# A chunked delta rule on eight cores: keys times state ahead of the product with the inverse

## The chip, the cores and the metric

The kernel runs on all eight cores of one Trainium2 chip, in two dies of four cores. The time is the device time of the slowest core, in microseconds (us); lower is better. Each core has a tensor engine (TensorE, PE in the rows; PEld is its weight load), a vector engine (VectorE, DVE), a scalar engine (ScalarE, ACT), a general one (GpSimd, POOL) and an engine that issues DMAs (SP). Each engine works through its own queue in order, and engines wait for each other by semaphores.

## The reference

One layer of a hybrid decoder for a prompt of 1024 tokens and eight sample tokens: an input projection, three groups of heads side by side (a convolution group, a gated delta rule, an attention with forgetting), an output projection and a feed-forward block. The change concerns the delta rule of the prompt, which for six heads of 64 features goes through the tokens in chunks, with a state S (64 x 64 per head) that runs from chunk to chunk:

```python
lower = where(strict, (kb @ k.T) * decay, 0)          # kb = k * beta
tmat  = inverse(lower + I)
u = tmat @ (v * beta)
w = tmat @ (kb * exp(gcum))
# from chunk to chunk
v_new = u - w @ S
o     = (q * exp(g)) @ S + qk @ v_new
S     = S * exp(g_last) + (k * exp(g_last - g)).T @ v_new
```

`v_new` is `tmat @ (v * beta) - tmat @ (kb * exp(gcum)) @ S`, so the inverse can also be applied once, to `v * beta - beta * exp(gcum) * (k @ S)`.

## The kernel before

Core n computes the prompt's tokens up to its own block of 128, so that the cores need nothing of each other; all run the same program, the shorter prompts padded with zeros in front. The program is a row of phases, each closed by a barrier of all engines: load and normalise, project and convolve, `delta_rule`, `attend`, and `mix_and_feed`.

`delta_rule` uses chunks of 128 tokens, eight of them (`NC`). The inverse of a chunk is built in six levels, and each level is a product on TensorE (`lower_times_t`, L1479, L1484, L1490), a copy with a change of sign on ScalarE (`copy_x`), a second product (`next_t`, L1502, L1510, L1513, L1517) and, on VectorE, taking the wanted blocks out (`take_level` L1358, `take_quads`, `take_half` L1375) and turning them (`turn_t` L1381). Because these steps wait for each other, four chunks are in work at once: round q starts chunk q (`new`: `gram`, `new_lower`, the first level's input from `turn_first`), does levels 1 to 3 of chunk q-1 (`lo`), levels 4 to 6 of chunk q-2 (`hi`) and the state's update of chunk q-3 (`done`). There are eleven rounds, 0 to 10; rounds 3 to 7 have all four. The order of each engine's instructions within a round is written out by hand, one list for each engine.

The steps that the change touches, in the order of a round:
- `turn_rows(hi)` (TensorE, L1550) turns keys and values into two PSUM banks `stage`; `scale_rows(hi)` (VectorE) makes `vb` = values times beta (L1421), `ke` = keys times beta times the decay (L1422) and `kd` (L1425).
- `from_state(done)` (TensorE, L1575): minus w times the state, into the PSUM banks `update` and `out`; `new_values(done)` (VectorE, L1388) adds u; `from_values(done)` (TensorE, L1590) makes the state's sums; `new_state(done)` (VectorE, L1397) adds them to the state.
- `values_and_keys(hi)` (TensorE): u by the inverse and `vb` (L1560), w by `ke` and the inverse (L1564). Both wait for `take_half(hi)`. ScalarE copies them out (`copy_u` L1240, `copy_w` L1246).

The end of TensorE's and of VectorE's round reads:

```python
# TensorE                          # VectorE
lower_times_t(lo, 3)               scale_rows(hi)
lower_times_t(hi, 6)               take_level(lo, 3); turn_t(lo, 3)
next_t(lo, 3)                      new_values(done)
from_state(done)                   take_half(hi)
next_t(hi, 6)                      turn_first(new)
from_values(done)                  new_state(done)
values_and_keys(hi)
```

In the last round the queries' product with the state (L1584) and `from_values`' second half (L1596) give the output; ScalarE copies it out (L1271). In round 7 VectorE also does `new_products` (L1414), and `turn_rows` waits for it.

Of the kernel before, what the change touches and what calls it, by code (L numbers as in the profile page):

```python
# [1138 lines left out]
def delta_rule(nc, m):  # L1139
# [9 lines left out]
    with Phase(nc) as ctx:  # L1149
# [12 lines left out]
        ke, vb, u, v_new = [put(n, of_rows) for n in ("ke", "vb", "u", "v_new")]  # L1162
        qd = far("qd", of_features)
        neg_w = far("neg_w", of_features)
# [21 lines left out]
                 "ws_done", "s_done", "o_done", "q_exp_done", "decay_done", "u_copied", "w_copied", "o_copied",  # L1186
                 "beta_decayed", "lt_done", "qk_done", "ke_done", "kd_done", "vb_done", "v_new_done", "s_added",
                 "first_masked", "tt_init")
        (state_zero, keep_ready, qd_ready, diff_added, gram_done, q_gram_done, rows_done, uw_done, ws_done, s_done,
         o_done, q_exp_done, decay_done, u_copied, w_copied, o_copied,  # L1190
         beta_decayed, lt_done, qk_done, ke_done, kd_done, vb_done, v_new_done, s_added,
         first_masked, tt_init) = semaphores(nc, ctx, *["dl_" + n for n in names])
# [13 lines left out]
        with nc.Block() as block:  # L1206
# [10 lines left out]
            def _(act):  # L1217
# [18 lines left out]
                def copy_u(c):  # L1236
                    act.wait_ge(uw_done, 2 * c + 1)
                    if c > 0:
                        act.wait_ge(v_new_done, c)
                    act.copy(u[:], by_rows(stage[0])).then_inc(u_copied, 1)  # L1240

                def copy_w(c):
                    act.wait_ge(uw_done, 2 * c + 2)
                    if c > 0:
                        act.wait_ge(ws_done, c)
                    act.mul(neg_w[:], wide(stage[1]), -1.0).then_inc(w_copied, 1)  # L1246

                for new, lo, hi, done in rounds():
# [18 lines left out]
                    if hi is not None:  # L1267
                        copy_u(hi)
                        copy_w(hi)
# [4 lines left out]
            def _(pool):  # L1274
# [12 lines left out]
                def first_t(c):  # L1287
                    turned = tt[c % 3][:, 1]
                    pool.wait_ge(lt_done, c + 1)
                    if c >= 3:  # L1290
                        pool.wait_ge(uw_done, 2 * (c - 2))
# [32 lines left out]
            def _(dve):  # L1324
# [58 lines left out]
                def new_values(c):  # L1383
                    dve.wait_ge(ws_done, c + 1)
                    dve.wait_ge(u_copied, c + 1)
                    if c > 0:
                        dve.wait_ge(s_done, c)
                    dve.tensor_tensor(v_new[:].rearrange("p (e i) d -> p e (i d)", e=2),  # L1388
                                      u[:].rearrange("p (e i) d -> p e (i d)", e=2), ps[:, update:out + 1, 0:PAIRS * HD],
                                      ALU.add).then_inc(v_new_done, 1)  # L1390

# [25 lines left out]
                def scale_rows(c):  # L1417
                    dve.wait_ge(rows_done, c + 1)
                    if c > 0:
                        dve.wait_ge(uw_done, 2 * c)  # L1420
                    dve.tensor_tensor(split(vb), turned(1), over_d(m.beta[:, c]), ALU.mult).then_inc(vb_done, 1)  # L1421
                    dve.tensor_tensor(split(ke), turned(0), over_d(m.beta_exp[:, c]), ALU.mult).then_inc(ke_done, 1)  # L1422
                    if c >= 2:
                        dve.wait_ge(s_done, c - 1)
                    dve.tensor_tensor(split(kd[c % 2]), turned(0), over_d(m.exps[:, 1, c]), ALU.mult).then_inc(kd_done, 1)  # L1425

                for new, lo, hi, done in rounds():
# [6 lines left out]
                    if hi is not None:  # L1434
                        turn_t(hi, 4)
                    if new == 0:
# [24 lines left out]
                    if done is not None:  # L1461
                        new_state(done)

            @block.tensor
            def _(pe):
# [55 lines left out]
                def gram(c):  # L1521
                    if c >= 3:
                        pe.wait_ge(u_copied, c - 2)
                        pe.wait_ge(w_copied, c - 2)
# [16 lines left out]
                def turn_rows(c):  # L1541
# [3 lines left out]
                    if c > 0:  # L1545
                        pe.wait_ge(u_copied, c)
                        pe.wait_ge(w_copied, c)
# [5 lines left out]
                def values_and_keys(c):  # L1553
                    pe.wait_ge(vb_done, c + 1)
                    pe.wait_ge(ke_done, c + 1)
                    pe.wait_ge(kd_done, c + 1)
                    for part in range(2):
                        pe.wait_ge(t_added[c % 2], of_level(c, LEVELS, part))
                        for h in heads_of(part):
                            last = pe.matmul(by_rows(stage[0])[:, h], tt[c % 3][:, 1, h], vb[:, h], start=True, stop=True)  # L1560
                    last.then_inc(uw_done, 1)
                    for h in by_pairs:
                        e, i = where(h)
                        last = pe.matmul(wide(stage[1])[e, i], ke[:, h], tt[c % 3][:, 1, h], start=True, stop=True)  # L1564
                    last.then_inc(uw_done, 1)

                def from_state(c):
                    pe.wait_ge(w_copied, c + 1)
                    if c > 0:
                        pe.wait_ge(s_added, c)  # L1570
                    else:
                        pe.wait_ge(state_zero, 1)
                    for h in by_pairs:
                        e, i = where(h)
                        last = pe.matmul(ps[:, (update, out)[h // PAIRS], i * HD:(i + 1) * HD], neg_w[e, i], m.state[e, i],  # L1575
                                         start=True, stop=True)
                    last.then_inc(ws_done, 1)
                    if c < LAST:
                        return
                    pe.wait_ge(qd_ready, 1)  # L1580
                    pe.wait_ge(v_new_done, NC)
# [886 lines left out]
```

## Time and profile before

| what | us |
|---|---|
| median of three runs | 677.53 |
| lowest and highest of them | 676.43, 680.29 |
| profiled execution, its own time | 680.77 |
| span of its slowest core (core 1) | 679.0 |
| TensorE busy in that span | 619.0 (91%) |
| VectorE busy | 299.5 (44%) |
| GpSimd busy, ScalarE busy | 176.0, 175.4 |

The profiled execution is one more run of the same program, read by the hardware profiler. The span goes from the first to the last instruction of a core. Busy time is the time in which an engine has an instruction in work; a TensorE that is busy isn't therefore at its peak. The "granted clock" is the share of TensorE's full speed (2.4 GHz) that it was given; it has two levels here, 1.00 and 0.50, and in the last phase 0.81 as well.

### The profile page before, as it was taken

Reading aid. Unit: us, or ns where it says so; the run is one execution under the profiler, and the core shown is the slowest. Engines: PE = TensorE matmul, PEld = TensorE weight load, DVE = VectorE, ACT = ScalarE, POOL = GpSimd, SP = SyncE. Lnnn points to the kernel's source line nnn. Section 1 sums busy time; section 2 is a strip of 40 time slices with the busy share of each in tenths; the row PEclk is TensorE's granted clock in tenths of the full one; section 3 lists DMA queues with packets and bytes.
Section 4 is the critical chain, followed back from the end, with each engine's and each line's share of the span. In section 5 each row is a group of like instructions: output and inputs, shape, how many; then the busy total and the mean of one; then the engine's idle time right before and its main releaser. Section 6 shows DMA issues by size and latency. Waiting matters only on the chain. (4 is left out here: it accounts for less than half of the span.)

```text
span 679.0 us, 11872 instructions; the slowest of 8 cores (661.6 to 679.0 us)
## 1 busy us (share of the span) xinstructions
PE 619.0 (91%) x4962; PEld 578.3 (85%) x4962; DVE 299.5 (44%) x679; ACT 175.4 (26%) x323; POOL 176.0 (26%) x135
## 2 busy tenths in 40 slices
PE   2999999999979996899999989877989999999994
PEld 2897799999969984888999989735789899999994
DVE  3862346465572225558766757415420610101113
ACT  4642523221342241332332332113301200000002
POOL 0520783121133415545544430028000000000000
PEclk9999856999989997889999999667958988888997
DMA  8560242121123134322230000047009999998000
GB/s 219 166 173 0 61 118 65 32 63 32 32 68 90 35 106 90 99 80 91 80 90 14 14 13 2 1 126 249 16 2 255 315 303 303 301 296 303 1 1 32
DMA packets 61278, 73.61 MB, mean 108 GB/s; under 512 B 5155, under 2 KB 51888, under 8 KB 61221
## 3 DMA queue, kind: packets, MB, share of 16 engines
q1 hardware_dynamic: 58651, 68.27, 34.2%
q0 software_dynamic: 2272, 4.09, 2.5%
q8 instruction: 40, 0.66, 0.4%
q10 hardware_dynamic: 302, 0.49, 0.2%
q14 instruction: 13, 0.11, 0.1%
HBM read 71.58 MB, written 1.33 MB: 107 GB/s over the span
## 5 line engine op out<-in xcount | busy, mean ns | idle before, releaser
L813 PE MATMUL pc_main<-h_hi,in_whi 128*128 128x342 f32 (+1 forms) x320 | 83.9, 335 | 3.4 <-DVE full L995 3.4
L2138 PE MATMUL mf_ps<-mf_h,st_raw 128*128 128x129 f32 x672 | 86.5, 296 | 0.0
L2138 PEld LDWEIGHTS mf_ps<-mf_h,st_raw 128*128 128x128 f32 x672 | 85.6, 212 | 0.0
L674 POOL TENSOR_TENSOR in_wlo<-in_raw,in_whi 128x1024 fp32r<-128x1024 f32 x21 | 49.9, 2378 | 131.1 <-ACT in_whi L826 131.1
L813 PE MATMUL pc_main<-h_lo,in_whi 128*128 128x342 f32 (+1 forms) x320 | 82.0, 329 | 0.0
L813 PE MATMUL pc_main<-h_hi,in_wlo 128*128 128x342 f32 (+1 forms) x320 | 81.8, 329 | 0.0
L813 PEld LDWEIGHTS pc_main<-h_hi,in_whi 128*128 128x128 f32 x320 | 63.2, 214 | 4.1 <-issue 3.7
L813 PEld LDWEIGHTS pc_main<-h_lo,in_whi 128*128 128x128 f32 x320 | 63.9, 214 | 0.2 <-issue 0.2
L813 PEld LDWEIGHTS pc_main<-h_hi,in_wlo 128*128 128x128 f32 x320 | 63.7, 213 | 0.0
L1479 PE MATMUL dl_ps<-df_tt,dl_lt 128*128 128x128 f32 x384 | 53.2, 296 | 8.5 <-DVE df_tt L1350 8.5
L1358 DVE COPY_PREDICATED df_tt<-c_levels,dl_ps 128x384 f32<-128x384 int32 x64 | 37.9, 592 | 52.1 <-PE dl_ps L1502 48.8
L1479 PEld LDWEIGHTS dl_ps<-df_tt,dl_lt 128*128 128x128 f32 x384 | 49.2, 207 | 11.8 <-DVE df_tt L1350 9.5
L1230 ACT ACTIVATE dl_x<-dl_ps 128x384 f32<-128x384 f32 x64 | 31.4, 491 | 76.4 <-PE dl_ps L1479 76.4
L1502 PE MATMUL dl_ps<-dl_x,df_tt 128*128 128x128 f32 x384 | 49.5, 283 | 0.0
L1502 PEld LDWEIGHTS dl_ps<-dl_x,df_tt 128*128 128x128 f32 x384 | 45.7, 195 | 1.1
L2126 PE MATMUL mf_ps<-mf_hid,st_raw 128*128 128x129 f32 x352 | 45.2, 293 | 0.0
L2126 PEld LDWEIGHTS mf_ps<-mf_hid,st_raw 128*128 128x128 f32 x352 | 44.3, 209 | 0.0
L2299 DVE TENSOR_TENSOR mf_gated<-mf_ps,mf_chain 128x258 f32<-128x258 f32 x11 | 4.7, 427 | 69.1 <-PE mf_ps L2138 69.1
L1381 DVE STREAM_TRANSPOSE df_tt<-df_tt 128x384 f32<-128x384 f32 x64 | 32.1, 547 | 0.2
L826 ACT CAST in_whi<-in_raw 128x1024 fp32r<-128x1024 f32 x21 | 21.9, 1046 | 32.9 <-PE pc_main L813 31.5
L490 PE MATMUL ps_rows<-wv_hi,h_hi 128*128 128x402 f32 (+1 forms) x72 | 26.7, 370 | 3.8 <-DVE h_lo L432 3.7
L2229 ACT ACTIVATE mf_gated<-mf_gated 128x258 f32<-128x258 f32 x11 | 4.6, 419 | 95.4 <-DVE mf_gated L2299 95.4
(425 smaller groups left out, 967.6 us busy)
## 6 DMA issues: line engine op xcount, KB each, us to landing
in_raw<-in_w_in SPq DMA_DIRECT2D x22, 512.0 KB, 3.8
st_raw<-in_w_gate SPq DMA_DIRECT2D x11, 1024.0 KB, 15.4
st_raw<-in_w_up SPq DMA_DIRECT2D x11, 1024.0 KB, 16.6
st_raw<-in_w_down SPq DMA_DIRECT2D x11, 1024.0 KB, 14.0
d_rows<-delta_rows SPq DMA_DIRECT2D x8, 768.0 KB, 6.6
ld_x<-in_x_rows SPq DMA_DIRECT2D x8, 512.0 KB, 6.6
st_raw<-in_w_out SPq DMA_DIRECT2D x4, 1024.0 KB, 9.8
bias<-c_rows SPq DMA_DIRECT2D x6, 512.0 KB, 7.3
```

The lines of the kernel that those rows point to most:

```text
L490: last = pe.matmul(ps[0:n, c % 4, 0:NV], a, b[:, k], start=(k == 0 and i == 0), stop=(k == KD - 1 and i == 2))
L674: pool.tensor_tensor(ring.lo[s % ring.RAW][:], ring.raw[s % ring.RAW][:], ring.hi[s % ring.HIGH][:].bitcast(F32), ALU.subtract).then_inc(w ...
L813: last = pe.matmul(main[s % 2][:, g, 0:width], a[s % len(a)][:, k], c[:, k, cols], start=(k == 0 and n == 0), stop=(k == KD - 1 and n == 2))
L826: act.copy(ring.hi[s % ring.HIGH][:], ring.raw[s % ring.RAW][:]).then_inc(w_hi, 1)
L1230: act.mul(x[s][:, part_of(part)], of_slot(s, part), -1.0).then_inc(x_copied[s], 1)
L1358: dve.copy_predicated(tt[c % 3][:, 0, part_of(part)], chosen(lv), of_slot(s, part)).then_inc(t_added[s], 1)
L1381: dve.transpose(flat(c, 1, part), flat(c, 0, part)).then_inc(t_turned[c % 2], 1)
L1479: last = pe.matmul(of_slot(s, part)[:, n], low[:, h], t[:, 0, h], start=True, stop=True)
L1502: last = pe.matmul(of_slot(s, part)[:, n], t[:, 1, h], by[:, h], start=True, stop=True)
L2126: mm = pe.matmul(of_tile(f), st.raw[n][:, k - first, f * P:(f + 1) * P], moving[:, k, 0:TOK], start=(k == 0 and f % 3 == 0), stop=(k == la ...
L2138: mm = pe.matmul(ps[:, bank, f * TOK:(f + 1) * TOK], st.raw[n][:, k, f * P:(f + 1) * P], h2[:, k], start=(k == 0), stop=(k == KD - 1))
L2299: dve.tensor_tensor(gated[g % 2][:], of_pair(gate_bank(g)), over_pair(chains[1][:, 1]), ALU.mult).then_inc(gate_scaled, 1)
```

## The change

The delta rule takes the inverse once per chunk. TensorE multiplies the untouched keys of a chunk with the state (`keys_times_state`), VectorE scales this by beta times the decay (`from_keys`) and subtracts it from `vb` (`left`), and TensorE applies the inverse to the difference; the result is `v_new` itself, copied out by ScalarE. The product that made w, its copy, `ke` and the addition `new_values` go. As `v_new` of a chunk is now made at the end of its `hi` round, the state's update (`from_values`, `new_state`) stands near the beginning of the following round, and `keys_times_state` behind `turn_rows`. In the round of the last chunk the queries' product with the state comes ahead of the product with the inverse.

```diff
@@ ScalarE
-                def copy_u(c):
-                    act.wait_ge(uw_done, 2 * c + 1)
+                def copy_values(c):
+                    act.wait_ge(uw_done, c + 1)
                     if c > 0:
-                        act.wait_ge(v_new_done, c)
-                    act.copy(u[:], by_rows(stage[0])).then_inc(u_copied, 1)
-
-                def copy_w(c):
...
-                    act.mul(neg_w[:], wide(stage[1]), -1.0).then_inc(w_copied, 1)
+                        act.wait_ge(s_done, c)
+                    act.copy(v_new[:], by_rows(stage[0])).then_inc(v_new_done, 1)
@@ VectorE
-                def new_values(c):
...
                 def scale_rows(c):
                     dve.wait_ge(rows_done, c + 1)
                     if c > 0:
-                        dve.wait_ge(uw_done, 2 * c)
+                        dve.wait_ge(left_done, c)
                     dve.tensor_tensor(split(vb), turned(1), over_d(m.beta[:, c]), ALU.mult).then_inc(vb_done, 1)
-                    dve.tensor_tensor(split(ke), turned(0), over_d(m.beta_exp[:, c]), ALU.mult).then_inc(ke_done, 1)
...
+                def leave_values(c):
+
+                    dve.wait_ge(ws_done, c + 1)
+                    dve.tensor_tensor(split(from_keys), ps[:, update:out + 1, 0:PAIRS * HD].rearrange(
+                        "p e (i d) -> p e i d", i=PAIRS), over_d(m.beta_exp[:, c]), ALU.mult).then_inc(scaled, 1)
+                    dve.wait_ge(scaled, c + 1)
+                    dve.wait_ge(vb_done, c + 1)
+                    if c > 0:
+                        dve.wait_ge(uw_done, c)
+                    dve.tensor_tensor(left[:], vb[:], from_keys[:], ALU.subtract).then_inc(left_done, 1)
@@ order on VectorE
                     if hi is not None:
                         turn_t(hi, 4)
+                    if done is not None:
+                        new_state(done)
...
                     if hi is not None:
                         scale_rows(hi)
+                        leave_values(hi)
...
-                    if done is not None:
-                        new_values(done)
...
-                    if done is not None:
-                        new_state(done)
@@ TensorE
-                def values_and_keys(c):
-                    pe.wait_ge(vb_done, c + 1)
-                    pe.wait_ge(ke_done, c + 1)
+                def values(c):
+                    pe.wait_ge(left_done, c + 1)
                     pe.wait_ge(kd_done, c + 1)
...
-                            last = pe.matmul(by_rows(stage[0])[:, h], tt[c % 3][:, 1, h], vb[:, h], start=True, stop=True)
+                            last = pe.matmul(by_rows(stage[0])[:, h], tt[c % 3][:, 1, h], left[:, h], start=True, stop=True)
                     last.then_inc(uw_done, 1)
-                    for h in by_pairs:
-                        e, i = where(h)
-                        last = pe.matmul(wide(stage[1])[e, i], ke[:, h], tt[c % 3][:, 1, h], start=True, stop=True)
-                    last.then_inc(uw_done, 1)
-
-                def from_state(c):
-                    pe.wait_ge(w_copied, c + 1)
+
+                def keys_times_state(c):
                     if c > 0:
                         pe.wait_ge(s_added, c)
+                        pe.wait_ge(scaled, c)
...
-                        last = pe.matmul(ps[:, (update, out)[h // PAIRS], i * HD:(i + 1) * HD], neg_w[e, i], m.state[e, i],
-                                         start=True, stop=True)
+                        last = pe.matmul(ps[:, (update, out)[h // PAIRS], i * HD:(i + 1) * HD], m.full[e, T_KB + i, tokens(c)],
+                                         m.state[e, i], start=True, stop=True)
...
+                def queries_times_state():
                     pe.wait_ge(qd_ready, 1)
-                    pe.wait_ge(v_new_done, NC)
+                    pe.wait_ge(scaled, NC)
...
@@ order on TensorE
                     if hi is not None:
                         lower_times_t(hi, 4)
+                    if done is not None:
+                        from_values(done)
...
                     if hi is not None:
                         turn_rows(hi)
+                        keys_times_state(hi)
...
-                    if done is not None:
-                        from_state(done)
                     if hi is not None:
                         next_t(hi, 6)
-                    if done is not None:
-                        from_values(done)
+                    if hi == LAST:
+                        queries_times_state()
                     if hi is not None:
-                        values_and_keys(hi)
+                        values(hi)
```

## Rows read from the trace of the kernel before

**Rows 1.** Spans and mean granted TensorE clock of the cores: the slowest.
```profile
core 1: 679.0 us, clock 0.889
```

**Rows 2.** Core 1, busy time by stretch: full rounds; clock stands ahead of the DMA columns.
```profile
340.00:360.00 20.00, 19.62 (x250) 18.21 (x248) 14.42 (x33) 6.45 (x13) 9.76 (x6) 1.00 0.28 78
```

**Rows 3.** Timeline of TensorE, core 1, rounds 5 and 6: start, us, instructions, [idle before].
```profile
341.52 2.94 PE L1479 MATMUL dl_ps<-df_tt,dl_lt 128*128 128x128 f32 x24
...
356.54 0.89 PE L1575 MATMUL dl_ps<-c_state,df_neg_w 64*128 64x64 f32 x12
...
357.35 0.91 PE L1517 MATMUL dl_ps<-df_tt,dl_x 64*64 64x64 f32 x12
...
358.64 0.57 PE L1590 MATMUL dl_ps<-dl_v_new,dl_kd 128*64 128x64 f32 x12 [0.38 <-DVE dl_v_new L1388]
...
359.19 1.52 PE L1560 MATMUL dl_ps<-dl_vb,df_tt 128*128 128x64 f32 x12
...
360.64 0.88 PE L1564 MATMUL dl_ps<-df_tt,dl_ke 128*64 128x128 f32 x12
...
361.45 2.94 PE L1479 MATMUL dl_ps<-df_tt,dl_lt 128*128 128x128 f32 x24
```

**Rows 4.** Timeline of VectorE, core 1, the same rounds.
```profile
350.95 1.26 DVE L1358 COPY_PREDICATED df_tt<-c_levels,dl_ps 128x384 f32<-128x384 int32 x2 [0.43 <-PE dl_ps L1502]
...
355.36 0.55 DVE L1425 TENSOR_TENSOR dl_kd<-dl_ps,c_exps 128x384 f32<-128x384 f32 x1
...
355.97 1.27 DVE L1358 COPY_PREDICATED df_tt<-c_levels,dl_ps 128x384 f32<-128x384 int32 x2
...
358.07 0.52 DVE L1388 TENSOR_TENSOR dl_v_new<-dl_u,dl_ps 128x384 f32<-128x384 f32 x1
...
358.51 0.53 DVE L1375 COPY df_tt<-dl_ps 64x384 f32<-64x384 f32 x1
...
359.92 0.61 DVE L1397 SCALAR_TENSOR_TENSOR c_state<-c_state,c_totals,dl_ps 128x64 f32<-128x64 f32 x3
...
365.10 2.60 DVE L1358 COPY_PREDICATED df_tt<-c_levels,dl_ps 128x384 f32<-128x384 int32 x4 [4.57 <-PE dl_ps L1502]
```

**Rows 5.** Timeline of TensorE, core 1: end of round 2, start of 3, round 7.
```profile
297.83 1.52 PE L1560 MATMUL dl_ps<-dl_vb,df_tt 128*128 128x64 f32 x12 [1.28 <-DVE df_tt L1375]
...
300.10 4.51 PE L1479 MATMUL dl_ps<-df_tt,dl_lt 128*128 128x128 f32 x24
...
394.33 0.85 PE L1550 MATMUL dl_ps<-c_ident,full 128*128 128x128 f32 x6 [1.52 <-issue]
```

**Rows 6.** Busy time and clock: cores 1 and 5 after round 2, core 7 in round 7.
```profile
300.00:310.00 10.00, 10.00 (x99) 9.54 (x96) 4.44 (x9) 3.94 (x8) 1.82 (x1) 0.83 0.02 9
...
300.00:310.00 10.00, 10.00 (x143) 9.43 (x142) 7.64 (x16) 3.09 (x8) 4.78 (x3) 1.00 0.41 56
...
390.00:400.00 10.00, 8.48 (x77) 7.84 (x78) 6.60 (x15) 2.51 (x5) 3.22 (x4) 0.83 0.01 2
```

**Rows 7.** Timeline, core 1, rounds 9 and 10, all engines.
```profile
433.50 0.91 PE L1590 MATMUL dl_ps<-dl_v_new,dl_kd 128*64 128x64 f32 x12
...
434.37 2.79 PE L1560 MATMUL dl_ps<-dl_vb,df_tt 128*128 128x64 f32 x12
...
437.10 1.55 PE L1564 MATMUL dl_ps<-df_tt,dl_ke 128*64 128x128 f32 x12
...
437.20 0.48 ACT L1240 COPY dl_u<-dl_ps 128x384 f32<-128x384 f32 x1 [5.99 <-PE dl_ps L1560]
...
438.69 0.49 ACT L1246 ACTIVATE df_neg_w<-dl_ps 128x384 f32<-128x384 f32 x1 [1.01 <-PE dl_ps L1564]
...
439.24 1.55 PE L1575 MATMUL dl_ps<-c_state,df_neg_w 64*128 64x64 f32 x12 [0.59 <-ACT df_neg_w L1246]
...
441.53 2.00 PE L1584 MATMUL dl_ps<-df_qd,c_state 64*64 64x128 f32 x12 [0.75 <-DVE dl_v_new L1388]
...
443.46 0.91 PE L1590 MATMUL dl_ps<-dl_v_new,dl_kd 128*64 128x64 f32 x12
```

More of the change, by code:

```diff
@@ L1161, in delta_rule @@
         kd = [put(f"kd{n}", of_rows) for n in range(2)]
-        ke, vb, u, v_new = [put(n, of_rows) for n in ("ke", "vb", "u", "v_new")]
+        vb, from_keys, left, v_new = [put(n, of_rows) for n in ("vb", "from_keys", "left", "v_new")]
         qd = far("qd", of_features)
-        neg_w = far("neg_w", of_features)
         rows = m.rows
@@ L1185, in delta_rule @@
         names = ("state_zero", "keep_ready", "qd_ready", "diff_added", "gram_done", "q_gram_done", "rows_done", "uw_done",
[L1186 to L1192, printed above, removed]
+                 "ws_done", "s_done", "o_done", "q_exp_done", "decay_done", "o_copied", "beta_decayed", "lt_done", "qk_done",
+                 "kd_done", "vb_done", "scaled", "left_done", "v_new_done", "s_added", "first_masked", "tt_init")
+        (state_zero, keep_ready, qd_ready, diff_added, gram_done, q_gram_done, rows_done, uw_done,
+         ws_done, s_done, o_done, q_exp_done, decay_done, o_copied, beta_decayed, lt_done, qk_done,
+         kd_done, vb_done, scaled, left_done, v_new_done, s_added, first_masked, tt_init) = semaphores(
+             nc, ctx, *["dl_" + n for n in names])
         slot_names = ("x_done", "tt_done", "x_copied", "t_added", "t_turned")
@@ L1267, in _ @@
                     if hi is not None:
-                        copy_u(hi)
-                        copy_w(hi)
+                        copy_values(hi)
                 act.wait_ge(o_done, 1)
@@ L1290, in first_t @@
                     if c >= 3:
-                        pool.wait_ge(uw_done, 2 * (c - 2))
+                        pool.wait_ge(uw_done, c - 2)
                     pool.tensor_tensor(turned, lt[c % 3][:], over_h(m.levels[:, 0]), ALU.mult).then_inc(first_masked, 1)
@@ L1381, in turn_t @@
                         dve.transpose(flat(c, 1, part), flat(c, 0, part)).then_inc(t_turned[c % 2], 1)
-                def new_values(c):
[L1384 to L1390, printed above, removed]
                 def new_state(c):
@@ L1522, in gram @@
                     if c >= 3:
-                        pe.wait_ge(u_copied, c - 2)
-                        pe.wait_ge(w_copied, c - 2)
+                        pe.wait_ge(v_new_done, c - 2)
                     elif c >= 1:
@@ L1545, in turn_rows @@
                     if c > 0:
-                        pe.wait_ge(u_copied, c)
-                        pe.wait_ge(w_copied, c)
+                        pe.wait_ge(v_new_done, c)
                     for bank, t in zip(stage, (T_KB, T_VB)):
@@ L1587, in from_values @@
                     pe.wait_ge(v_new_done, c + 1)
+                    pe.wait_ge(scaled, c + 1)
                     for h in by_pairs:
```

5 lines of the change are left out of this document (removed).

## The prediction

> **What bounds the kernel now.** I read the spans and clocks of the cores first. The profiled execution took 680.77 us; its slowest core spans 679.0 us at a mean granted clock of 0.889 [rows 1], so 1.77 us lie around the span. It stands 3.24 us above the median of the runs shown, 677.53 us. The sum below is made as a difference inside this execution and then set against the median.
>
> The kernel is a row of phases with a barrier of all engines behind each, and the diff touches one of them, `delta_rule`. Whatever that phase ends earlier, the end moves by. Its full rounds are nearly full for TensorE: 19.62 of 20.00 us busy, clock 1.00, VectorE 14.42 us [rows 2]. That doesn't yet say which of the two ends last, so I read the two queues of one round against each other [rows 3, 4]. A round lasts 19.93 us (341.52 to 361.45). At its start VectorE is idle for 4.57 us until `next_t` delivers: there TensorE sets the pace. Late in the round it is the other way: TensorE waits 0.38 us for `new_values` before `from_values`, and the copy of `take_half` ends at 359.04 (358.51 + 0.53), just ahead of the 359.19 at which `values_and_keys` starts. So the loop of a round is: TensorE from `values_and_keys` to `next_t`, VectorE from there to `take_half`, back to TensorE. Only work on that loop counts; an engine's total doesn't.
>
> **The change, part by part, in a full round (rounds 3 to 6 and, without `new`, 8: five of them).**
> - The product of keys with the inverse goes: 360.64 to 361.45, **-0.81 us**, on the loop, as the next round's first matmuls stand behind it [rows 3]. Its ScalarE copy goes too; that lies beside TensorE's work in a full round and is worth nothing there.
> - `from_values` moves behind `lower_times_t(hi, 4)`, ahead of `next_t(lo, 1)`. It takes 0.55 us (358.64 to 359.19), and that is where VectorE waits 4.57 us for TensorE, so it is **+0.55 us** on the loop [rows 3, 4]. Its inputs aren't late: the single ScalarE copy takes 0.48 us and TensorE has 24 matmuls (2.94 us) to do first [rows 3, 7].
> - `keys_times_state` has `from_state`'s shape and so its price, 0.81 us (356.54 to 357.35). It moves ahead of `lower_times_t(lo, 3)` and makes `next_t(lo, 3)` that much later. VectorE takes that result at 355.97, right behind the product `kd` that ends at 355.91 [rows 4]: the two engines meet there with nothing to spare. On VectorE's side `from_keys` and `left` (two ops) take the place of `ke` ahead of this point. Each is like `kd` or `v_new` in size (0.55 and 0.52 us); with `left` waiting for `from_keys` of its own engine the side grows by some 0.6 us. TensorE's side grows by 0.81 us, less what it was early. I take +0.75. Behind it `new_values` goes, 0.44 us (358.07 to 358.51). `take_half`, and with it the product with the inverse, comes 0.31 us later: **+0.31 us**.
> - `new_state` (0.61 us) moves from the end of VectorE's round, where 4.57 us of idle time hid it, ahead of `new_lower`. There 0.43 us of idle time ahead of 350.95 covers most of it [rows 4]; the 0.18 us left over are inside the time by which VectorE waits for the later `next_t(lo, 3)`. Zero; without that cover 0.18 us a round.
>
> Sum of a full round: -0.81 + 0.55 + 0.31 = **+0.05 us**, five rounds +0.25. Bounds: with VectorE's 0.6 in place of 0.75 it is -0.10, with 0.81 and the uncovered 0.18 it is +0.29; -0.5 to +1.5 us for five. Round 2, which has no `done` yet, has neither `from_values` nor `new_values`: -0.81 + 0.75 = -0.06. In round 7 `turn_rows` waits for `new_products` (1.52 us [rows 5]), so the 0.18 of `new_state` passes through and the 0.81 of `keys_times_state` isn't met by VectorE's own growth: -0.81 + 0.55 + 0.18 + 0.81 - 0.44 = +0.3. Together **+0.5 us**.
>
> **The last chunk.** Behind its product with the inverse nothing else is left to hide work, at half clock [rows 7]. Before, 9.09 us pass from the start of that product (434.37) to `from_values` (443.46): the product 2.73 us, keys product at 437.10, copy of w at 438.69, `from_state` at 439.24, `new_values`, the queries' product at 441.53, 1.93 us. Afterwards the product (2.73) is followed by one copy (0.48 and some 0.17 of hand-over on both sides) and `from_values`: 3.38 us, **-5.7 us**. Against that, round 9 takes in the queries' product, 1.93 us, ahead of the product, and gives `from_values` (433.50 to 434.37, 0.87) away: +1.06. Its `from_values` comes early, between 0 and +0.55, as `next_t(hi, 4)` alone is left there and waits for ScalarE's copies too: +0.3. `keys_times_state` moves from behind `lower_times_t(hi, 6)` to ahead of it, into a time when that waits for VectorE anyway: between 0 and its 0.81 at full clock are saved, taken as -0.35. Sum **-4.7 us**; the ends give -4.1 and -5.45, and I widen them by some 0.3 for hand-overs to -3.8 and -5.7.
>
> Without the clock the change gives -4.7 + 0.5 = **-4.2 us**.
>
> **The clock.** With `from_state` and `from_values` gone from in front of the product with the inverse, TensorE has nothing there while VectorE works on: 0.38 + 0.55 + 0.31 = **1.24 us idle in one piece** in every round from 2 to 8, seven of them. The trace shows such a gap: in round 2 TensorE waits 1.28 us at this very place, and the granted clock then falls from 2.4 to 1.2 GHz: the 24 matmuls that open round 3 take 4.51 us in place of 2.94, **+1.57 us** [rows 3, 5]. With 0.38 us idle the clock stays at 1.00 in this core's full rounds [rows 2]. A gap doesn't always do it: after 1.28 us it fell on five of the eight cores (0 to 4, as the row of core 1; 5 to 7 held, as that of core 5), after the 1.52 us of round 7 on two (6 and 7, as the row of core 7) [rows 6]. Seven falls in sixteen gaps; seven gaps of 1.24 us would have 1.75 falls at the lower of the two rates and 4.4 at the higher. I take 2.5, nearer the lower, as the gap is a little shorter and dense matmuls instead of the keys product's half-width ones now follow it. The slowest core has one such fall already (round 2), so 1.5 are new: **+2.4 us**; bounds 0 and six (+9.4).
>
> The Trainium skill ("TensorE: Matmul & The Clock Gate", section "A second HAM failure mode: psum-queue depth-cycling") tells of a kernel whose TensorE idles for short times between groups of matmuls so often that the clock swings between its levels, and speaks against this change. By that rule every one of the seven gaps would cost; by the rows some do. The fall in round 2 agrees with it, the six cores that held after 1.52 us don't.
>
> **Sum:** -4.2 + 2.4 = -1.8 us: 679.0 in the profiled execution's terms, **675.7 us** against the median of 677.53.
>
> **Rivals.**
> 1. *The clock holds* (no new fall). For it: six of eight cores held after 1.52 us. Against: five of eight fell after 1.28. -4.2 us, 673.3. Chance 0.25.
> 2. *The clock falls in nearly every round.* The place is the wait for `take_half`; the price 1.57 us each; with five new falls (+7.9) the tail's gain is gone and the kernel slower by more than 0.5%; with all six -4.2 + 9.4 = +5.2, 682.7. For it: the same place fell on five cores. Against: rounds with a bigger gap held. Chance 0.12. (The section of the Trainium skill named above would lead here.)
> 3. *The change does little*: VectorE's queue, not TensorE, sets the later half, `from_keys` and `left` cost 0.55 each with a full hand-over, and the round grows by 0.45: seven rounds +3.1 in place of +0.5, with the 1.5 falls -4.7 + 3.1 + 2.4 = +0.8, 678.3. For it: the two engines tie at 355.97. Against: VectorE gives `new_values` up in the same half. Chance 0.16.
>
> **How the numbers follow.** The forecast, one or two new falls, has 0.47; its own range is 674 to 677.5. The range of 672.0 to 680.5 takes in rivals 1 and 3 and leaves out rival 2 and a tail at its best bound. Half a per cent, 3.4 us, is about what a measurement of this kernel tells from no change. Faster by more: rival 1 and a part of the forecast (one fall, tail at -5.7), 0.33. Slower by more: rival 2 and a little, 0.14. Within: 0.53.
>
> **What would show it.** In the profile after: full rounds of 19.9 to 20.1 us where the clock holds; a wait of TensorE of about 1.2 us ahead of the one product with the inverse; VectorE's idle time at a round's start up from 4.57 to some 4.9 us (4.57 + 0.61 of `new_state` - 0.31 + 0.05); `from_values` of the last chunk some 3.4 us behind the start of its product; and after the gaps, two or three stretches at 0.50 in the rounds. The prediction is wrong if the gap is much shorter than 1 us or much longer than 1.5, if the clock falls never or always, or if the tail gives under 3.8 us.

## The result, and the profile after

The changed kernel takes 693.82 us in the median of five runs (687.65 to 695.56), the kernel before 680.29 beside it: a ratio of 1.017, 95% interval 1.0115 to 1.0224. It is slower, and lies outside the range of the prediction. On another chip, in twelve runs, it took 680.67 against 669.90 and the ratio was 1.0096 (1.0037 to 1.0154). Ratios leave out the runs in which one die is over 1% longer than the other at a lower clock, or that take over 1.5% more than the kernel's fastest; medians don't, and as only four of the twelve runs of the changed kernel are kept there, its median is 1.6% above and its ratio 1.0%.

First the cores of the profiled execution (691.38 us): span and mean granted clock.

```profile
core 2: 672.6 us, clock 0.899
core 3: 689.6 us, clock 0.875
```

The eight spans lie between 672.6 and 689.6, and the time is that of the slowest, core 3. Next, the span cut at the first `gram`, the eighth `gram`, the first matmul of `attend` and of `mix_and_feed`: busy time by stretch, the clock behind the bracketed counts. The kernel before on its slowest core, 1:

```profile
253.90:387.00 133.10, 121.81 (x1360) 111.60 (x1360) 87.32 (x177) 40.67 (x79) 68.91 (x43) 0.95 0.25 71
...
387.00:451.30 64.30, 57.49 (x661) 49.86 (x660) 33.73 (x76) 14.07 (x31) 8.65 (x11) 0.83 0.05 12
...
451.30:507.40 56.10, 46.33 (x270) 36.71 (x270) 24.60 (x49) 15.20 (x30) 17.08 (x14) 0.71 0.36 110
...
507.40:679.00 171.60, 162.09 (x1255) 158.43 (x1255) 31.20 (x81) 16.61 (x38) 0.00 (x0) 0.86 0.68 209
```

After, on core 3:

```profile
253.50:399.50 146.00, 129.86 (x1322) 119.49 (x1322) 90.27 (x178) 38.23 (x74) 70.42 (x43) 0.88 0.29 65
...
399.50:464.70 65.20, 57.21 (x600) 49.92 (x598) 33.03 (x76) 12.58 (x28) 8.16 (x10) 0.78 0.05 14
...
464.70:521.30 56.60, 45.99 (x271) 36.90 (x270) 25.09 (x50) 15.19 (x30) 17.09 (x14) 0.71 0.31 106
...
521.30:689.60 168.30, 158.81 (x1255) 154.51 (x1255) 31.29 (x81) 16.61 (x38) 0.00 (x0) 0.88 0.68 213
```

The stretch of the rounds is 12.9 us longer (133.1 to 146.0), and its clock goes from 0.95 to 0.88. The stretch behind it, with the last chunk that was to give the gain, is 0.9 longer. Of the rest, `attend` adds 0.5, and the end, which the change doesn't touch, gives 3.3 back (it takes 160.7 to 171.6 us on the eight cores before, 166.1 to 168.4 after). So the loss is in the rounds. There are two kinds of them. One in which the clock holds (core 2; start, us, instructions, idle before):

```profile
357.86 0.89 PE L1559 MATMUL dl_ps<-c_state,full 64*128 64x64 f32 x12
...
361.05 1.60 PE L1493 MATMUL dl_ps<-dl_x,df_tt 128*128 128x128 f32 x12
...
364.78 1.52 PE L1548 MATMUL dl_ps<-dl_left,df_tt 128*128 128x64 f32 x12 [1.29 <-DVE df_tt L1366]
...
366.14 2.90 PE L1470 MATMUL dl_ps<-df_tt,dl_lt 128*128 128x128 f32 x24
...
368.97 0.57 PE L1575 MATMUL dl_ps<-dl_v_new,dl_kd 128*64 128x64 f32 x12
...
369.47 2.94 PE L1493 MATMUL dl_ps<-dl_x,df_tt 128*128 128x128 f32 x24
```

VectorE in the same round:

```profile
354.57 0.62 DVE L1379 SCALAR_TENSOR_TENSOR c_state<-c_state,c_totals,dl_ps 128x64 f32<-128x64 f32 x3
...
360.40 0.55 DVE L1411 TENSOR_TENSOR dl_from_keys<-dl_ps,c_beta_exp 128x384 f32<-128x384 f32 x1
...
360.98 0.81 DVE L1417 TENSOR_TENSOR dl_left<-dl_vb,dl_from_keys 128x384 f32<-128x384 f32 x1
...
362.02 1.27 DVE L1349 COPY_PREDICATED df_tt<-c_levels,dl_ps 128x384 f32<-128x384 int32 x2 [0.24 <-PE dl_ps L1493]
...
364.12 0.51 DVE L1366 COPY df_tt<-dl_ps 64x384 f32<-64x384 f32 x1
...
370.44 2.60 DVE L1349 COPY_PREDICATED df_tt<-c_levels,dl_ps 128x384 f32<-128x384 int32 x4 [4.86 <-PE dl_ps L1493]
```

`keys_times_state` (L1559) stands ahead of the first products of levels 3 and 6, `from_values` (L1575) between `lower_times_t(hi, 4)` (366.14) and `next_t(lo, 1)` (369.47), and TensorE waits 1.29 us for `take_half` (L1366) ahead of `values` (L1548), where it waited 0.38 for `new_values` before [rows 3]. This round lasts 20.22 us, from one `gram` to the next, against 19.93 before. The other kind, on core 3:

```profile
334.02 0.94 PE L1520 MATMUL dl_ps<-full 64*128 64x128 f32 x12
...
346.68 2.38 PE L1548 MATMUL dl_ps<-dl_left,df_tt 128*128 128x64 f32 x12 [1.28 <-DVE df_tt L1366]
...
348.86 5.34 PE L1470 MATMUL dl_ps<-df_tt,dl_lt 128*128 128x128 f32 x24
...
357.50 0.71 PE L1520 MATMUL dl_ps<-full 64*128 64x128 f32 x8
...
334.00:357.50 23.50, 22.22 (x236) 20.78 (x235) 14.65 (x32) 5.95 (x12) 9.98 (x6) 0.85 0.27 66
```

The wait is the same 1.28 us, but the clock falls to the lower level behind it: the 24 matmuls of L1470 take 5.34 us in place of 2.90, the round 23.48 (334.02 to 357.50), and its mean clock is 0.85 (last row). On all cores long rounds last 21.85 or 23.47 us and a few more: **a fall costs 1.63 or 3.25 us, where 1.57 was taken**. From the fourth to the eighth `gram` (32 rounds on eight cores) the clock falls in 15 after and in 2 before. In four of the 15 TensorE also stands for 0.42 to 1.67 us in the middle of `next_t`, for which the trace names no releaser; the other eleven have the wait of 1.28 us alone. Core 3 has three in a row there and one in the round ahead: 24.29, 24.05, 23.47, 21.85, 20.22 us.

The round ahead, between the third and the fourth `gram`, is a case of its own. VectorE, GpSimd and TensorE, core 0:

```profile
296.20 0.55 DVE L1411 TENSOR_TENSOR dl_from_keys<-dl_ps,c_beta_exp 128x384 f32<-128x384 f32 x1
...
296.79 2.14 DVE L1417 TENSOR_TENSOR dl_left<-dl_vb,dl_from_keys 128x384 f32<-128x384 f32 x1
...
295.14 1.48 POOL L1273 TENSOR_TENSOR df_decay<-c_keep,c_cums 128x768 f32<-128x768 f32 x1
296.70 1.81 POOL L1276 TENSOR_TENSOR df_decay<-df_decay,d_rows 128x768 f32<-128x768 f32 x1
...
298.39 0.91 PE L1508 MATMUL dl_ps<-df_tt,dl_x 64*64 64x64 f32 x12
...
301.39 1.74 PE L1548 MATMUL dl_ps<-dl_left,df_tt 128*128 128x64 f32 x12 [2.10 <-DVE df_tt L1366]
```

The subtraction `left` (L1417) takes 2.14 us in place of 0.55. It ends just after an instruction of GpSimd that began 0.09 us ahead of it (296.70 + 1.81 = 298.51; 296.79 + 2.14 = 298.93). So `take_half` is late, TensorE waits 2.10 us, and the clock fell here on all eight cores (22.6 to 24.3 us, against 19.46 and, with a fall, 21.05 before). In later rounds `left` takes 0.81, where it meets the end of another instruction of GpSimd. The Trainium skill ("SBUF — State Buffer", section "Who interferes with whom") says that a VectorE instruction with two inputs in SBUF and a GpSimd instruction that reads SBUF exclude each other, and that the one which started first keeps the other waiting. The rows agree: `from_keys`, with one input in PSUM, keeps its 0.55 us while GpSimd's instruction of 295.14 to 296.62 runs.

The last chunk on core 3:

```profile
453.52 2.82 PE L1548 MATMUL dl_ps<-dl_left,df_tt 128*128 128x64 f32 x12
...
456.37 0.48 ACT L1238 COPY dl_v_new<-dl_ps 128x384 f32<-128x384 f32 x1 [5.78 <-PE dl_ps L1548]
...
456.90 0.91 PE L1575 MATMUL dl_ps<-dl_v_new,dl_kd 128*64 128x64 f32 x12 [0.57 <-ACT dl_v_new L1238]
```

From the start of its product to `from_values` 3.38 us pass (453.52 to 456.90), against 9.09 before [rows 7]. From the eighth `gram` to the phase's end it is 56.5 to 58.1 us on seven cores and 65.2 on core 3, against 62.4 to 65.4 before.

### The profile page after: what moved, and what is told of

It reads as the page before. It is cut to its first block and busy times, and to the rows that moved or that the text cites. A ratio compares the mean times of both kernels' runs of the same rounds, so it can differ in the third digit from the quotient of the medians.

```text
span 689.6 us, 11656 instructions; the slowest of 8 cores (672.6 to 689.6 us)
## 1 busy us (share of the span) xinstructions
PE 622.9 (90%) x4866; PEld 582.4 (84%) x4866; DVE 302.5 (44%) x679; ACT 171.4 (25%) x315; POOL 177.0 (26%) x135
## 3 DMA queue, kind: packets, MB, share of 16 engines
HBM read 71.58 MB, written 1.33 MB: 106 GB/s over the span
## 5 line engine op out<-in xcount | busy, mean ns | idle before, releaser
L2124 PE MATMUL mf_ps<-mf_h,st_raw 128*128 128x129 f32 x672 | 83.7, 290 | 0.0
L2124 PEld LDWEIGHTS mf_ps<-mf_h,st_raw 128*128 128x128 f32 x672 | 82.9, 206 | 0.0
L1470 PE MATMUL dl_ps<-df_tt,dl_lt 128*128 128x128 f32 x384 | 62.6, 330 | 8.5 <-DVE df_tt L1341 8.5
L1470 PEld LDWEIGHTS dl_ps<-df_tt,dl_lt 128*128 128x128 f32 x384 | 58.2, 239 | 11.0 <-DVE df_tt L1341 9.5
L813 PEld LDWEIGHTS pc_main<-h_hi,in_wlo 128*128 128x128 f32 x320 | 63.9, 214 | 0.0
L1493 PE MATMUL dl_ps<-dl_x,df_tt 128*128 128x128 f32 x384 | 50.9, 286 | 0.4 <-issue 0.4
L1493 PEld LDWEIGHTS dl_ps<-dl_x,df_tt 128*128 128x128 f32 x384 | 46.3, 197 | 2.0 <-issue 0.5
L2112 PE MATMUL mf_ps<-mf_hid,st_raw 128*128 128x129 f32 x352 | 43.8, 287 | 0.0
L2112 PEld LDWEIGHTS mf_ps<-mf_hid,st_raw 128*128 128x128 f32 x352 | 42.9, 203 | 0.0
```

Of the source, the lines that this page charges most:

```text
L813: last = pe.matmul(main[s % 2][:, g, 0:width], a[s % len(a)][:, k], c[:, k, cols], start=(k == 0 and n == 0), stop=(k == KD - 1 and n == 2))
L1470: last = pe.matmul(of_slot(s, part)[:, n], low[:, h], t[:, 0, h], start=True, stop=True)
L1493: last = pe.matmul(of_slot(s, part)[:, n], t[:, 1, h], by[:, h], start=True, stop=True)
L2112: mm = pe.matmul(of_tile(f), st.raw[n][:, k - first, f * P:(f + 1) * P], moving[:, k, 0:TOK], start=(k == 0 and f % 3 == 0), stop=(k == la ...
L2124: mm = pe.matmul(ps[:, bank, f * TOK:(f + 1) * TOK], st.raw[n][:, k, f * P:(f + 1) * P], h2[:, k], start=(k == 0), stop=(k == KD - 1))
```

## The experiments

The kernels ran in three groups, each beside the kernel before on one chip (medians of 669.64, 669.90 and 669.35 us); the times expected for the first kernels start from the 680 us of the first chip. No computation is left out in any; where matmuls or a product are added, nobody reads their result. "Rounds with a fall" are counted among the 32 rounds between the fourth and the eighth `gram`, in one profiled run of each kernel.

| kernel | median us | ratio to before | round, clock held | rounds with a fall |
|---|---|---|---|---|
| changed | 680.67 | 1.0096 (1.0037 to 1.0154) | 20.22 | 19 |
| with five matmuls in the gap | 673.04 | 1.0014 (0.9977 to 1.0051) | 20.22 | 2 |
| with two | 678.68 | none | 20.22 | 1 |
| before, with an idle time | 686.03 | 1.0265 (1.0176 to 1.0353) | 20.66 | 24 |
| `left` from PSUM | 673.43 | 1.0028 (0.9989 to 1.0066) | 20.22 | 16 |
| first product moved into the gap | 657.55 | 0.9789 (0.9740 to 0.9838) | 18.89 | 0 |
| before, product moved | 662.24 | 0.9889 (0.9851 to 0.9927) | 19.82 | 2 |
| both: product moved, `left` from PSUM | 652.72 | 0.9751 (0.9708 to 0.9795) | 18.89 | 0 |

**The gap filled.** Five constant matmuls stand where TensorE waits:

```diff
@@ TensorE, ahead of the queries and of values(hi)
+                    if hi is not None and lo is not None:
+                        pe.wait_ge(kd_done, hi + 1)
+                        for _ in range(5):
+                            pe.matmul(ps[:, stage[1], W:512], m.ones[:], m.levels[:, 0], start=True, stop=True)
```

> The changed kernel with five matmuls of constants (128 columns, into unused columns of a bank) in the wait of TensorE ahead of the product with the inverse; no result depends on them. Theory A (the lost time is the clock: the 1.28 us wait in one piece sets off falls to 1.2 GHz): no stretch at 0.50 from round 3 to 8 on any core, every full round 20.2 to 20.4 us, 673 to 678 us. Theory B (the rounds themselves are longer, by VectorE's queue, the sharing of memory with GpSimd and the moved products, and the clock is a bystander): 688 us or more, as in the changed kernel.

The profiled run took 664.99 us; none of the 32 rounds had a fall. On core 2, the filler (L1623; a matmul leaves two rows, so five are x10) ends where `values` begins:

```profile
362.66 0.91 PE L1508 MATMUL dl_ps<-df_tt,dl_x 64*64 64x64 f32 x12
...
363.50 1.38 PE L1623 MATMUL dl_ps<-c_levels,c_ones 128*128 128x128 f32 x10
...
364.85 1.52 PE L1548 MATMUL dl_ps<-dl_left,df_tt 128*128 128x64 f32 x12
```

The other four runs lie between 674.27 and 722.63 us, so both kernels were timed again side by side:

> The changed kernel itself once more, beside the two edited forms of it, so that the three stand against one run of the kernel before. Theory (falls of the granted clock make the loss): on a chip where the kernel before takes about 669 us it takes 676 to 690, with rounds of 20.2 us where the clock holds and 21.8 or more where it falls, and cores that differ from each other by over 8 us. Rival (the moved instructions make the loss, the clock is a by-product): every core the same, rounds of 20.2 us everywhere and a loss of under 2 us.

The changed kernel took 680.67 us, with 19 falls; its eight spans differ by 18 us (663.0 to 681.4).

> The changed kernel with five constant matmuls in the gap, timed in more rounds. Theory (the falls cost the difference): rounds of 20.2 us on every core, 662 to 667 us, 0.3 to 1% under the kernel before and 2 to 4% under the changed kernel of the same chip. Rival (the falls are only half of the loss): within 1% of the changed kernel.

673.04 us, 1.1% under the changed kernel and level with the kernel before; the two falls left stand behind a stall of another kind, 1.8 and 3.1 us in the middle of `next_t` (L1493), for which the trace names no releaser. From the first `gram` to `attend`, the core that takes longest needs 211.2 and 214.9 us in the two profiles of the changed kernel, 198.9 in this one and 199.2 in the kernel before: there the falls make the loss. The whole time follows only in part: 662 to 667 us, 2 to 4% under the changed kernel, were expected, and 1.1% is nearer to the rival (within 1%). Part of what is missing shows in the stretch with the last chunk, core 2 and core 1 of the first filled run, from the eighth `gram` to `attend`:

```profile
392.70:452.40 59.70, 54.27 (x620) 47.47 (x620) 32.94 (x75) 12.60 (x28) 8.19 (x10) 0.86 0.03 11
...
384.10:437.50 53.40, 47.91 (x621) 42.57 (x620) 32.98 (x76) 12.60 (x28) 7.57 (x9) 1.00 0.04 8
```

With the clock held (1.00) that stretch takes 53.4 us, at a mean clock of 0.86 59.7, and in the profiled run of the longer comparison up to 63.5, where the changed kernel has 56.5 to 58.1 on most cores of its first profile. So what the rounds win is partly lost there again; why the clock is lower there wasn't tested. On one core more is lost in `attend`, which the change doesn't touch: the slowest core of the longer comparison's profile, core 1, has no fall in the rounds, but takes 66.3 us there at a clock of 0.60, where the other seven take 53.7 to 56.7.

**A shorter gap.** The same with `range(2)`:

> The changed kernel with two constant matmuls in place of five ahead of the product with the inverse. Five take 1.38 us and close the gap of 1.28; two should take about 0.55, so that TensorE waits some 0.75 us in one piece. If the number of falls goes with the length of the gap, some cores still fall, in fewer rounds than the changed kernel: 5 to 15 us of half clock per core in the rounds, 668 to 680 us. If only a gap as long as 1.28 us matters, none falls and the time is that with five, some 665. If any repeated wait there does it, as many fall as in the changed kernel, 676 to 690.

```profile
361.96 0.71 PE L1623 MATMUL dl_ps<-c_levels,c_ones 128*128 128x128 f32 x4
...
363.31 1.52 PE L1548 MATMUL dl_ps<-dl_left,df_tt 128*128 128x64 f32 x12 [0.64 <-DVE df_tt L1366]
```

The wait left is 0.64 us (core 2). It makes one fall in 32 rounds, behind another stall of 1.06 us; so repeated waits of 0.64 hold here, and the same waits of 1.28 don't. Round 2 still waits 1.45 us in this kernel, and the clock falls there on all eight cores; the rounds behind hold all the same, so a fall in round 2 doesn't bring on the later ones. Its time isn't settled: five runs lie between 667.56 and 694.06 us, and the slowest core of the profiled one (678.68), core 1, again takes 66.2 us in `attend`.

**The idle time alone.** The kernel before gets one unused product of 640 numbers a partition on VectorE ahead of `new_values`, so that `from_values` has to wait; nothing else is added (but a tile `spare`) or moved:

```diff
@@ VectorE, kernel before, ahead of new_values(done)
+                    if done is not None and lo is not None:
+                        dve.tensor_tensor(spare[:], m.levels[:], m.levels[:], ALU.mult)
```

> The kernel before with one VectorE instruction on constants (640 elements) ahead of new_values in rounds 3 to 8, its result unused, so that TensorE waits about 1.1 us in one piece ahead of from_values in place of 0.38. Theory A: rounds of 20.7 us where the clock holds and 1.6 or 3.3 us more where it falls, falls in two to five of the six rounds on the slowest core: 688 to 697 us. Theory B: 0.75 us for each of six rounds, clock at 1.00 in the rounds: 682 to 686 us.

686.03 us, 2.65% slower. The wait of `from_values` (L1593 there) on cores 1 and 2, in one fence because the kernel is one:

```profile
341.72 0.80 PE L1593 MATMUL dl_ps<-dl_v_new,dl_kd 128*64 128x64 f32 x12 [1.11 <-DVE dl_v_new L1389]
...
346.69 3.90 PE L1482 MATMUL dl_ps<-df_tt,dl_lt 128*128 128x128 f32 x24
...
340.30 0.57 PE L1593 MATMUL dl_ps<-dl_v_new,dl_kd 128*64 128x64 f32 x12 [1.12 <-DVE dl_v_new L1389]
...
343.11 2.94 PE L1482 MATMUL dl_ps<-df_tt,dl_lt 128*128 128x128 f32 x24
```

The clock of cores 1 and 2 from 310 to 390 us:

```profile
310.00:390.00 80.00, 75.54 (x855) 69.86 (x854) 53.66 (x114) 20.79 (x42) 36.49 (x23) 0.87 0.28 57
...
310.00:390.00 80.00, 75.53 (x958) 70.14 (x952) 57.83 (x123) 25.14 (x51) 38.62 (x24) 1.00 0.29 61
```

The wait is 1.11 and 1.12 us, yet core 2 and core 3 keep 1.00 in every one of the four rounds (20.66 us), and the other six fall in every one (23.70 to 24.25; 0.87). So the idle time makes the falls without any of the change's other edits, and here a core falls in all four rounds or in none.

**One operand in PSUM.**

```diff
@@ VectorE, leave_values
-                    dve.tensor_tensor(split(from_keys), ps[:, update:out + 1, 0:PAIRS * HD].rearrange(
-                        "p e (i d) -> p e i d", i=PAIRS), over_d(m.beta_exp[:, c]), ALU.mult).then_inc(scaled, 1)
+                    keys = ps[:, update:out + 1, 0:PAIRS * HD].rearrange("p e (i d) -> p e i d", i=PAIRS)
+                    dve.tensor_tensor(keys, keys, over_d(m.beta_exp[:, c]), ALU.mult).then_inc(scaled, 1)
...
-                    dve.tensor_tensor(left[:], vb[:], from_keys[:], ALU.subtract).then_inc(left_done, 1)
+                    dve.tensor_tensor(split(left), split(vb), keys, ALU.subtract).then_inc(left_done, 1)
@@ TensorE, three waits for scaled become waits for left_done
```

> The changed kernel with the scaled product of keys and state left in PSUM, so that the subtraction behind it reads one operand from SBUF and one from PSUM in place of two from SBUF. In round 2 of the changed kernel that subtraction takes 2.14 us beside an instruction of GpSimd, against 0.56 alone, and TensorE's wait ahead of the product with the inverse is 2.10 us there; in later rounds the subtraction takes 0.81 and the wait is 1.28. Theory (two operands of SBUF make VectorE wait for GpSimd): the subtraction takes 0.5 to 0.6 us in every round, the wait of round 2 shrinks to about 0.6 us, and the time from the third to the fourth gram goes from 22.6 to 24.3 us down to 19.5 to 20. The wait of the later rounds stays at 1.25 to 1.3, since there the next step of VectorE waits for TensorE anyway. If the long wait of round 2 starts the falls of the later rounds, few rounds of 21.5 us or more are left and the time is 664 to 668 us; if the wait of 1.28 us makes them by itself, as many as before are left, 14 to 20 of 32, and the time is 672 to 682. Rival (the subtraction is slow for another reason): 2.1 us in round 2 as before.

Round 2 on core 0, GpSimd, VectorE and TensorE:

```profile
298.50 1.82 POOL L1276 TENSOR_TENSOR df_decay<-df_decay,d_rows 128x768 f32<-128x768 f32 x1
...
298.59 0.56 DVE L1417 TENSOR_TENSOR dl_left<-dl_vb,dl_ps 128x384 f32<-128x384 f32 x1
...
299.61 1.26 DVE L1349 COPY_PREDICATED df_tt<-c_levels,dl_ps 128x384 f32<-128x384 int32 x2 [0.47 <-PE dl_ps L1493]
...
302.36 1.52 PE L1548 MATMUL dl_ps<-dl_left,df_tt 128*128 128x64 f32 x12 [1.28 <-DVE df_tt L1366]
```

`left` takes 0.56 us also beside the same instruction of GpSimd: the two operands in SBUF were the cause. The wait shrinks from 2.10 to 1.28, not to 0.6, since the step behind `left` now waits 0.47 us for TensorE. At 1.28 the clock still falls there on every core (21.84 us, not 19.5 to 20; 20.22 is what it takes with the clock held, as the next kernel shows), and 16 falls remain: they don't need the longer wait of round 2. 673.43 us lies in the second branch of the expectation (672 to 682), near its lower end. With 16 falls it is level with the kernel that has five matmuls in the gap and 2 falls, so the count in one profile doesn't order the times.

With the filler as well:

> The same edit in the changed kernel that has five constant matmuls in the gap. Theory: no wait of over 0.3 us is left ahead of the product with the inverse in any round; the time from the third to the fourth gram shrinks from 21.0 to between 19.4 and 19.9 us, the other rounds stay at 20.2, and the time is 662 to 671 us. What is left beside the kernel before is then the rounds of 20.2 against 19.93 and the last chunk.

670.70 us; no wait is left ahead of `values`, and the stretch from the third to the fourth `gram` is 20.22, like the rounds behind it, not 19.4 to 19.9: `from_values` and the later `next_t(lo, 3)` cost there what they cost in every round. Three falls are left, each behind a stall of 1.7 to 2.65 us inside `next_t`.

**Work of the chunk in the gap.** The first product of level 4 of the chunk that is `hi` in the next round is needed anyway, and its inputs are there; it moves from the start of that round to the gap, its ScalarE copy with it:

```diff
@@ TensorE
-                    if hi is not None:
-                        lower_times_t(hi, 4)
...
                    if hi is not None:
                        next_t(hi, 6)
+                    if lo is not None:
+                        lower_times_t(lo, 4)
@@ ScalarE
-                    if hi is not None:
-                        copy_x(hi, 4)
...
+                    if lo is not None:
+                        copy_x(lo, 4)
                    if hi is not None:
                        copy_values(hi)
```

> The changed kernel with the first product of the next round's level 4 (lower_times_t of the lo chunk) taken out of the round's start and put into the wait ahead of the product with the inverse, its ScalarE copies ahead of that of the values. Theory A: the wait is gone, no falls, and a full round loses the product's 1.4 us at its start: 18.8 to 19.1 us, 663 to 669 us. Theory B: the time of the rounds follows VectorE's queue, which is as before: rounds stay near 20 us, 680 us or more.

> The changed kernel with the first product of level 4 of the hi chunk moved from the start of the following round to the place of the gap, timed in more rounds. Theory (with TensorE's wait closed the change is worth some 0.9 us a round and the last chunk's 5 us): 648 to 654 us, 2.3 to 3% under the kernel before, rounds of 18.9 us. Rival (the gap moves to another place and the clock falls there): rounds of over 20.4 us on some cores and above 660 us.

651.08 us in the profiled run of the first (four runs, 650.62 to 675.38), 657.55 in the median of the second (652.30 to 661.92), above the 648 to 654 that were expected, though its rounds are as expected. TensorE has no idle time left around `values` (core 0 of the second):

```profile
357.12 1.60 PE L1470 MATMUL dl_ps<-df_tt,dl_lt 128*128 128x128 f32 x12
...
358.56 1.64 PE L1548 MATMUL dl_ps<-dl_left,df_tt 128*128 128x64 f32 x12
...
360.05 1.56 PE L1470 MATMUL dl_ps<-df_tt,dl_lt 128*128 128x128 f32 x12
...
361.53 0.57 PE L1575 MATMUL dl_ps<-dl_v_new,dl_kd 128*64 128x64 f32 x12
```

The moved product (357.12) fills the place of the wait; the 12 matmuls behind `values` (360.05) are the next round's `lower_times_t(lo, 1)`, where 24 stood before the move. The round is 18.89 us, and there are no falls. The same move in the kernel before, between `next_t(hi, 6)` and `from_values`:

> The kernel before with the same move of lower_times_t(lo, 4), here between next_t(hi, 6) and from_values. Theory A and B alike: it fills the 0.38 us that TensorE waits and no more, full rounds 19.5 to 19.6 us, clock as before, 675 to 679 us against some 680. It tells how much of the gain of the move needs the change.

662.24 us, 1.1% under the kernel before. The full rounds give little of this (19.82 us in place of 19.93, as the gap was only 0.38 us; 19.5 to 19.6 were expected). More comes from round 2, whose wait of 1.28 us is closed: 18.31 us on all cores, where the kernel before has 19.46 or, with a fall, 21.05. With the gaps closed in both, the change is worth 0.93 us a round (19.82 against 18.89), near the 0.81 us of the product that goes; from the first `gram` to `attend` the core that takes longest needs 182.2 us in the first profile with the change and the move, 191.2 with the move alone.

**Both edits.**

> The same edit in the changed kernel that has the first product of level 4 moved into the gap. Without the edit the time from the third to the fourth gram is 19.66 us, and the kernel takes 650 to 660 us. Theory: that stretch shrinks by some 1.3 us to about 18.3, the other rounds stay at 18.9, and the time is 648 to 656 us, 2 to 3% under the kernel before. Rival (the edit delays a step that waits for the PSUM banks): rounds of over 19.2 us and above 660.

652.72 us (650.41 to 658.21), 2.5% under the kernel before. The stretch from the third to the fourth `gram` went from 19.66 to 18.89, not to 18.3. It is the fastest of all, though its interval and that of the move alone overlap.

## Why the prediction was wrong, point by point

- **The step that failed: the clock's term, "Seven falls in sixteen gaps", "I take 2.5", at 1.57 us each.** The gap was as forecast, 1.28 us in rounds 3 to 8 (1.24). The number was near: between the third and the eighth `gram`, five of the seven gaps, the clock falls in two to four rounds on every core, 2.9 on average. What failed is the price, read from one fall, and the core that it was reckoned for. A fall costs 1.63 or 3.25 us (the trace before held a dear one too: round 5 on core 5, 23.48 us against 19.93), and the average core loses 7.9 us in these five rounds (0.6 of it by other stalls), where 2.5 falls at 1.57 are 3.9. And the average core isn't timed: the kernel ends with the worst of eight. Falls come in rows on a core: core 3 had four in succession, and they cost 3.3, 3.8 (with 0.4 of another stall), 3.25 and 1.6 us over a round that holds (the first of them over the 21.02 us that this stretch takes without a fall). That is 12.0 us against the 1.6 of the one fall before, so +10.4 in place of +2.4. Nearest to this was rival 2, with a chance of 0.12; it gave +5.2 us, and at 1.57 us a fall even that was low (+13.5 by the medians). The rule cited from the Trainium skill ("TensorE: Matmul & The Clock Gate", "A second HAM failure mode: psum-queue depth-cycling") led there; what was set against it, the cores that held after 1.52 us in round 7, was a wait that comes once in the kernel, not in every round.
- **Round 2, "-0.06":** the stretch from the third to the fourth `gram` has the 0.55 of `from_values` at its end, so it was to grow by 0.49. Without a fall it grew by 1.56 (21.02 with the gap filled, against 19.46), and by 0.76 with the gap filled and `left` from PSUM (20.22). The 0.80 between them are `left`'s: that it "is like `kd` or `v_new` in size" holds only where GpSimd doesn't run, as those have an operand in PSUM and `left` has none.
- **A full round, "+0.05":** +0.29. With `from_values` VectorE's first step comes 0.65 later in place of 0.55, the end of the round gave 0.90 in place of 0.81, and the product with the inverse came 0.55 later in place of 0.31: `next_t(lo, 3)` starts 1.02 later, more than the 0.75 taken, and VectorE waits 0.24 for it. Inside the bounds (-0.10 to +0.29), at the upper one.
- **`new_state`, "zero":** it ends at 355.19 and VectorE still waits for TensorE later in the round. Right. VectorE's idle time at the round's start is 4.86, forecast 4.9.
- **The last chunk, "-4.7":** 3.38 us from its product to `from_values`, exactly as worked out. The whole stretch gave 5.8 to 7.4 us on seven cores (56.5 to 58.1 against a mean of 63.9), but nothing on core 3, whose clock is 0.78 there. The cores that gained are not the one that is timed. Round 7's +0.3 lies in that stretch and wasn't told apart.
- **The sum for core 3:** moved work +2.7 (1.56 + 4 x 0.29) in place of +0.7 (0.49 + 4 x 0.05), clock +10.4, both up to the eighth `gram`; +0.9 behind it, +0.5 in `attend`, -3.3 in the phases behind, and -0.4 as its first `gram` comes earlier: 10.8, where the span grew by 10.6 us (679.0 to 689.6).

What stays open is what decides whether a core falls: with the same program and the same wait, cores 2 and 3 held and six fell in the kernel before with an idle time, and core 3 held in all four rounds in the second profile of the changed kernel, in which cores 0 and 2 fell in every one. Nor is it shown why the filled kernels have a lower clock in the stretch with the last chunk, or some cores in `attend`.

## What to carry to other kernels

A step taken out of TensorE's queue was a gain here only with real work in the gap that it left: look for a product of a later step whose inputs are already there, and move it in (2.1 and 2.5% under the kernel before, which gains 1.1% by the move alone; with constant matmuls in the gap it was level). Price a repeated wait by the worst core, as a row of falls, not by the mean number of falls. Before a two-operand step goes on VectorE, see what GpSimd does at that time, and keep one operand in PSUM if it is there anyway.

## What the runs showed of the hardware that was not expected

- Waits of 1.11 to 1.29 us once a round of 20 make the clock fall in 15 to 24 of 32 rounds; with waits of 0.64 or 0.38 us it is 1 or 2, and in those rounds the wait or another stall was 0.77 to 1.33 us. The length of one wait doesn't settle it: in round 2, 1.28 us made a fall on two, five and eight of the eight cores in three kernels, 0.76 to 0.79 on none in the two runs with five matmuls in the gap, 1.43 and more on all eight.
- A VectorE subtraction with both operands in SBUF took 0.56 us at its shortest, 0.81 and 2.14 beside GpSimd; with one in PSUM 0.55 to 0.56 in all eight chunks.
- The spread of the cores in `attend` goes with the clock: core 3 of the kernel with the moved product took 65.2 us there at a clock of 0.61, core 0 54.6 at 0.75, and core 3 was that run's slowest.

```profile
438.80:504.00 65.20, 53.71 (x270) 43.99 (x270) 24.81 (x49) 15.31 (x30) 17.71 (x16) 0.61 0.32 102
...
436.60:491.20 54.60, 44.18 (x271) 35.47 (x271) 24.65 (x50) 15.20 (x30) 17.73 (x16) 0.75 0.37 117
```
